# ScalarE's order in the paired MLP steps: the first partial-product copy ahead of the rounding of the output weights

## What was changed

In each paired step, one of the four steps of the partial-product copies (P1) is issued on ScalarE ahead of the rounded copies of the output weights; before, it came behind them. The line that stood behind is moved, nothing else. The instructions and their waits are the same.

```diff
             else:
                 last = "made" if gated else "h"
                 parts = self.pair_parts_act(a, key, *(T["gt"][i] for i in pair), *(D.at(name, last, g - 1, i) for i in pair))
+            some(parts, 1)
             self.outs_high_act(a, o)
-            some(parts, 1)
             some(high, not opens)
             if before:
                 for i in range(before[1], before[1] + 2):
```

## What the kernel has to compute

```python
def squared_relu_mlp(h, w_in, w_out):
    return jnp.square(jax.nn.relu(h @ w_in)) @ w_out

def swiglu(h, w_gate, w_up, w_down):
    return (jax.nn.silu(h @ w_gate) * (h @ w_up)) @ w_down
```

## Where the time went without the edit

| | |
|---|---|
| median of 3 runs | 3405.07 us (3404.95 to 3406.98) |
| profiled execution | 3405.07 us, span 3403.2 us, mean granted TensorE clock 0.992 |
| TensorE busy | 3287.0 us, 97% |
| weight loads of TensorE | 2701.6 us, 79% |
| VectorE busy | 2073.1 us, 61% |
| GpSimd busy | 1810.5 us, 53% |
| ScalarE busy | 1109.5 us, 33% |
| chain that ended last | TensorE 78%, VectorE 15%, ScalarE 4%, DMA 2% |

### Its profile

The page is one execution under the profiler, slowest core; times in us unless marked ns, Lnnn a source line. Parts: engine busy times, 40 slices in busy tenths (PEclk is TensorE's granted clock), DMA queues, the critical chain, the costliest instruction groups (busy, mean ns, idle before and its releaser), DMA issues.

```text
span 3403.2 us, 51345 instructions
## 1 busy us (share of the span) xinstructions
PE 3287.0 (97%) x21318; PEld 2701.6 (79%) x21318; DVE 2073.1 (61%) x3132; ACT 1109.5 (33%) x2317; POOL 1810.5 (53%) x1387
## 2 busy tenths in 40 slices
PE   8999999999989999999999989999999999999998
PEld 7767788986768888888888778778887776768996
DVE  6544334548577776989752565564336657658665
ACT  2242011347444443444402532110002225234443
POOL 7526666731235546655675001767665745746563
PEclk9999999999989999999999999999999999999999
DMA  5203334230024342333323001432323635513331
GB/s 176 82 25 112 113 122 136 82 101 26 26 75 136 124 135 83 104 107 118 124 87 116 22 2 58 130 105 87 99 96 127 217 92 177 173 44 99 100 118 50
DMA packets 262152, 341.08 MB, mean 100 GB/s; under 512 B 10016, under 2 KB 202784, under 8 KB 259360
## 3 DMA queue, kind: packets, MB, share of 16 engines
q1 hardware_dynamic: 239408, 301.51, 27.4%
q10 hardware_dynamic: 22512, 36.28, 3.0%
HBM read 308.15 MB, written 25.43 MB: 98 GB/s over the span
## 4 chain that ended last, share of the span: by engine, by line
PE 78%; DVE 15%; ACT 4%; DMA 2%; issue 1%; POOL 1%; ACTq 0%; DVEq 0%; SPq 0%; POOLq 0%
PE bank L130 76%; DVE wlo L153 4%; DVE scr L153 2%; PE bank L133 2%; DVE macc L163 1%; DMA raw<-in_w_mlp_in 1%; DVE gt L153 1%; DMA raw<-in_ffn_w_gate 1%; ACT gt L148 1%; DVE hl L153 1%; DMA sq<-gates 1%; ACT ah L148 0%; ACT whi L148 0%; DVE st L168 0%; ACT L148 0%
## 5 line engine op out<-in xcount | busy, mean ns | idle before, releaser
L153 POOL TENSOR_TENSOR wlo<-raw,whi 128x512 fp32r<-128x512 f32 x762 | 1069.4, 1431 | 325.9 <-ACT whi L148 312.9
L160 POOL TENSOR_SCALAR whi<-raw 128x1024 fp32r<-128x1024 f32 x313 | 362.7, 1177 | 1046.7 <-PE bank L130 534.2
L130 PE MATMUL bank<-ah,whi 128*128 128x512 f32 (+1 forms) x2408 | 869.5, 361 | 31.6 <-ACT scr L148 5.4
L130 PE MATMUL bank<-ah,wlo 128*128 128x512 f32 (+1 forms) x2408 | 861.0, 358 | 0.0
L130 PE MATMUL bank<-al,whi 128*128 128x512 f32 (+1 forms) x2408 | 849.1, 357 | 0.9 <-DVE al L163 0.9
L130 PEld LDWEIGHTS bank<-ah,whi 128*128 128x128 f32 x2408 | 453.7, 188 | 121.8 <-ACT ah L148 8.2
L130 PEld LDWEIGHTS bank<-al,whi 128*128 128x128 f32 x2408 | 453.8, 189 | 77.0 <-DVE al L163 1.8
L130 PEld LDWEIGHTS bank<-ah,wlo 128*128 128x128 f32 x2408 | 454.0, 189 | 73.5 <-issue 0.2
L130 PE MATMUL bank<-hh,whi 128*128 128x512 f32 x1040 | 415.1, 399 | 17.6 <-DVE hl L153 15.0
L130 PE MATMUL bank<-hl,whi 128*128 128x512 f32 x1040 | 412.6, 397 | 0.0
L130 PE MATMUL bank<-hh,wlo 128*128 128x512 f32 x1040 | 412.2, 396 | 0.0
(11 more groups left out here) (484 smaller groups left out, 5483.6 us busy)
## 6 DMA issues: line engine op xcount, KB each, us to landing
raw<-in_w_in SPq DMA_DIRECT2D x34, 1024.0 KB, 5.3
raw<-in_w_mlp_in SPq DMA_DIRECT2D x32, 1024.0 KB, 5.5
raw<-in_w_mlp_out SPq DMA_DIRECT2D x32, 1024.0 KB, 5.7
raw<-in_w_ada SPq DMA_DIRECT2D x24, 1024.0 KB, 5.5
raw<-in_ffn_w_gate SPq DMA_DIRECT2D x22, 1024.0 KB, 5.4
raw<-in_ffn_w_up SPq DMA_DIRECT2D x22, 1024.0 KB, 5.3
raw<-in_w_ffn_in SPq DMA_DIRECT2D x22, 1024.0 KB, 6.1
raw<-in_w_out SPq DMA_DIRECT2D x16, 1024.0 KB, 5.1
```

Source lines behind the costliest of these rows:

```text
L130: return self.eng.matmul(out, lhsT, rhs, start=start, stop=stop, skip_group_check=True)
L153: return IDLE if self.eng is None else self.eng.tensor_tensor(out, a, b, op)
L160: return self.eng.tensor_scalar(out, a, s1, s2, op0, op1)
```

## On the chip

New time over old: 1.0146, so slower.

The changed kernel takes 3454.68 us (median of 4 runs, 3449.58 to 3465.32) against 3406.03 us before (3404.95 to 3408.06): 48.7 us more, ratio 1.0146, 95% interval 1.0121 to 1.0171. Its profiled execution took 3448.42 us, span 3446.5 us, 43.3 us more than the span before.

A forecast was written before the change was run, and what follows sets the result against it. TensorE was taken to bound the 50 paired steps, so only stalls between its products count. 26 + 7 - 4 = +29 us; predicted 3433 us, range 3418 to 3448, slower at 0.89.

The forecast's parts named there:

- the chain of waits in mlp1's ordinary steps: mlp1: four copies follow P1, GpSimd's low parts and S1 come late, U2 ends near 1128.8 instead of 1124.95, product 6 waits.
- the gated MLPs: ffn1 and ffn3: mostly nothing lost; about six ffn1 steps with an ada part lose 1 to 1.5 us more, 7 us.
- a gain of 4 us: ffn1: P1 no longer stands behind a late weight transfer; at most ScalarE's 5.4 us of waits go, 4 us counted.
- mlp1, put at 26 us: mlp1's squared-ReLU steps: product 6 waits for U2, 1.9 to 2.3 us in each of some 12.5 steps, 26 us.
- VectorE's `scr` and banks: ffn1 steps with an ada part: VectorE already late (a bank waited for, 1.74 us); about six lose 1 to 1.5 us more.

## Review

### Why the prediction was wrong

It forecast slower, by 29 us, and 3418 to 3448 us; the kernel came out 48.7 us slower, at 3454.68 us. The direction was right, and so was the chain of waits in mlp1's ordinary steps. What failed is the sum, in three of its terms: the gated MLPs were put at 7 us and lost 18.0; a gain of 4 us was counted that did not come; and mlp1, put at 26 us, lost 30.7.

These shortfalls (11.0, 4.0 and 4.7 us) are 19.7 us together, just what lies between 29 and 48.7. That they fit to the tenth is luck: in the profiled execution the rest of the kernel was 5.3 us shorter than before, and it lost 43.3 us in all; the timed runs were 6.3 us slower than it (median), where the difference was 1.0 us before.

**The main cause.** ScalarE now makes the rounded output weights behind P1 instead of during the previous output products. GpSimd, in order, makes their four low parts before the next pair's sums, so the first sum (S1) is late; ScalarE has S1's copy ahead of the partial-result copy U2; TensorE's product 6 needs U2. In one typical step TensorE stood idle for 1.86 us, ScalarE having waited 2.12 us for the sum. Of the 48.7 us, mlp1's steps (from its first to its 14th P1 copy) make about 31: with the change in the two gated MLPs alone the kernel was only 17.6 us slower than before. Delaying nothing but GpSimd's low parts until each step's P1, with ScalarE's old order, cost mlp1 18.4 us, and from its second P1 on 23.1 of the 29.3 us that the change costs there. With the sums made ahead of the low parts, the changed kernel's mlp1 fell from 331.3 to 317.6 us, and U2 held TensorE no more.

**mlp1: forecast 26 us, measured 30.7.** The forecast was product 6 waiting for U2, 1.9 to 2.3 us in each of some 12.5 steps. In ordinary steps this is what happened: product 5 started 0.27 us late and product 6 2.02 us. The gap from the first P1 to the second grew by 1.4 us. From the second P1 on, I summed by how much the starts of TensorE's matmuls exceed its normal pace (0.117 us for 256 columns, 0.233 for 512), on both timelines; the differences are:

| the changed kernel's mlp1, second to 14th P1 | us |
|---|---|
| product 6 waiting for U2 (12 times) | +20.8 |
| product 5 waiting for P5 (3.4 in three waits and nine starts of 0.27, less 2.1 before) | +3.7 |
| waits for VectorE (3.3 against 3.1) | +0.2 |
| the matmul right behind a late one, 0.11 late each time | +2.6 |
| other slow starts, nearly all at about half the pace | +2.0 |
| sum (266.9 to 296.2 is 29.3) | +29.3 |

So the one term of the forecast was too large, 20.8 us for 26: in the three steps where the pair lands late, product 6 lost only 0.3, 0.5 and 1.8 us, part of the delay having been paid at product 5 already. The losses at product 5, the late starts behind a wait and the slow stretches had not been in the sum. That 30.7 lies near 26 is thus in part luck.

Late transfers are not what made the loss: ScalarE waited 2.3 us for pairs of weights in mlp1, and 7.9 before.

**A gain of 4 us from P1 no longer standing behind late transfers: there was none.** TensorE's 5.4 us of waits for ScalarE in ffn1 were taken for waits on P1. They are not: on the timeline before, both stand ahead of the first matmul of product 5 (operand `ah`), which waits for P5, and P1 delayed no `h` product there. The waits for `scr` grew to 9.5 us, 9.3 of it ahead of product 5, as P5 now has more in front of it. One look at the tile that the waiting matmul reads would have told the copies apart.

Timeline of TensorE before, the two waits:

```profile
1457.46 0.38 PE L130 MATMUL bank<-ah,whi 128*128 128x256 f32 x1 [3.03 <-ACT scr L148]
...
1559.51 0.38 PE L130 MATMUL bank<-ah,whi 128*128 128x256 f32 x1 [2.41 <-ACT scr L148]
```

**Gated steps: "mostly nothing is lost", 7 us in ffn1 and none in ffn3; measured 9.3 and 8.7.** This is the largest of the three misses. For the ordinary gated step the forecast is right: ffn3's gaps from P1 to P1 stayed at 15.5 us. Two kinds of step were missed. The last group has two hidden tiles, so a step there handles four output slabs as in mlp1, not two: U2 came 8.8 us after P1, product 6 waited 2.35 us for it, and the last gap grew from 21.0 to 25.1 us. And at the opening of each group TensorE needs hidden tiles just made, and VectorE's low parts of them (`hl`) had become late, which stretched those gaps from 15.4 to 16.3 us (ffn3's first from 16.6 to 17.8). TensorE of the changed kernel in ffn3, then VectorE's two `hl` ahead of the first of these rows, changed and before:

```profile
3190.68 0.50 PE L130 MATMUL bank<-hh,whi 128*128 128x512 f32 x1 [0.57 <-DVE hl L153]
...
3377.44 0.36 PE L130 MATMUL bank<-h,whi 128*128 128x256 f32 x1 [2.35 <-ACT gt L148]
```

```profile
3187.14 3.49 DVE L153 TENSOR_TENSOR hl<-scr,hh 128x512 fp32r<-128x512 f32 x2
```

```profile
3148.90 1.28 DVE L153 TENSOR_TENSOR hl<-scr,hh 128x512 fp32r<-128x512 f32 x2
```

The `hl` are late in part because they themselves take longer, 3.49 us for two instead of 1.28; the last section shows why.

ffn1's loss was sized about right but not by the reason given: the forecast was VectorE's `scr` and banks, a wait that vanished (4.3 us before, none after); what came was P5, U2 and `hl`.

**The range.** A loss of 29 us on 3405 us gives 3434 us, and 3433 us was stated, a slip of no weight. The profiled execution, 3448.42 us, ended 0.4 us above the range of 3418 to 3448 us; the timed runs lie 1 to 17 us above that execution, at a mean granted clock of 0.988 to 0.992.

**What stays open.** The two halves of the change don't add. The next pair's first copy made four times in the old order cost 0.3 us in an ordinary step, but 3.3 to 5.2 us in the four steps with a late transfer, 20.6 us in mlp1. It also made that transfer later, and it held product 5 and never product 6; in the changed kernel those steps don't lose this, since its copies need weights that are already there. A kernel with GpSimd kept early and ScalarE's four copies in their new place can't exist, as the low parts need those copies, so ScalarE's pure share is bounded only: 0.27 to 0.3 us in each ordinary step. Why the timed runs of the changed kernel are slower than its profiled execution was not located in a trace.

### What to carry to other kernels

Before moving an instruction on an engine that works in order, follow its consumers on the other in-order engines: a producer that moves behind a wait drags its consumer to behind the same wait, and everything queued after that consumer too. Here 2 us of ScalarE's copies became 5.5 us of GpSimd's work in front of a sum that TensorE needed two hops later. And read from the stalled instruction's operands which of several equal-looking copies it waits for, and walk through every shape of step (opening, last, four slabs) before calling a stage free.

### What the runs showed of the hardware

VectorE and GpSimd slow each other. VectorE's low part of a hidden tile (128x512, both inputs in SBUF) has a median of 680 ns in mlp1 before the change and 1776 ns with it, where GpSimd makes its sums beside it; a GpSimd step on 128x512 takes 1.26 to 1.30 us alone and, in the changed kernel's sums, 1.56 to 1.75 beside VectorE. Tile `hl` on VectorE (ns min/median/max), before and changed, between 1100 and 1290 us:

```profile
L153 DVE TENSOR_TENSOR hl<-gt,hh x20: 676/680/1678, 1103.1 to 1287.7; 128x512 fp32r<-128x512 f32 x20
```

```profile
L153 DVE TENSOR_TENSOR hl<-gt,hh x16: 1770/1776/1789, 1112.8 to 1288.1; 128x512 fp32r<-128x512 f32 x16
```

The Trainium skill, "SBUF — State Buffer", section "Who interferes with whom", says that a VectorE instruction with two SBUF inputs contends with a GpSimd instruction that reads SBUF. The trace agrees, with 680 against 1776 ns; both engines were slowed, not one alone. Moving GpSimd's low parts behind P1 pushed its sums beside VectorE's low parts of S1 and of the hidden tiles: in one mlp1 step of the changed kernel, GpSimd's sums from 1137.75 to 1141.20 us ran beside VectorE's two `hl` from 1138.27 to 1141.75. S1 itself took 1.71 us against 1.26.

TensorE's granted clock fell right after some of these stalls. In the changed kernel with U2 ahead of the S1 copy, waits of 1.75 and 0.72 us ahead of the output products, at 1140.29 and 1141.99, were followed by matmuls that started 0.43 us apart instead of 0.233, and by the windows view (PE, PEld, DVE, ACT, POOL busy, then the granted clock) the share was 0.72 there:

```profile
1140.00:1146.00 6.00, 4.99 (x14) 3.65 (x15) 5.79 (x8) 2.29 (x5) 1.39 (x1) 0.72 0.02 4
1130.00:1140.00 10.00, 8.47 (x64) 7.65 (x63) 4.72 (x4) 5.65 (x12) 9.78 (x8) 1.00 0.31 105
```

0.43 against 0.233 us is about half the pace, the lower of the two levels (1.2 and 2.4 GHz). The same happened in the changed kernel's mlp1, as here behind a stall of 1.86 us at 1185.41:

```profile
1187.00:1190.00 3.00, 3.00 (x9) 2.32 (x9) 3.00 (x3) 2.23 (x5) 2.02 (x2) 0.50 0.10 34
```

So a small stall is paid a second time in some steps: of the twelve steps of mlp1 from the second P1 on, two had such a stretch, of some 3 us each, which cost about 1.5 us each. Before the change there was one of the same kind, behind a wait of 1.95 us for P5 at 1013.82. Each stall had a smaller price as well: the matmul behind the one that waited started 0.11 us later than the normal pace, on 28 occasions where there were 4 before.
